# Sample attention's value products with the operands exchanged, in four 32-column parts of TensorE's array; six convolution tiles moved into prompt attention

## The chip, the cores and the metric

One core of a Trainium2 chip runs the whole program. The metric is the device time of one execution in microseconds. A core has five engines with queues of their own that work in order: TensorE (PE; its weight loads are shown apart, as PEld), VectorE (DVE), ScalarE (ACT), GpSimd (POOL) and SyncE (SP, which here only issues DMAs). They wait for each other by semaphores.

## What is computed

One inference step of a two-layer decoder trunk, for a prompt of 256 tokens and for a sample group of 8 sequences with 4 new tokens each (288 token columns together). A layer has two feed-forward blocks and, between them, an input projection whose columns feed a Mamba-2 scan (with a short convolution ahead of it) and dilated attention with three head groups. The change touches sample attention and the convolution's place. Of the reference:

```python
def dilated_attn_sample(q, k, v, kv_buf, bias_tab, dil, window):
    '''q,k,v: (b, t, h, e) new tokens; kv_buf: (b, lb, 2, h, e) cached rows'''
    k_all = jnp.concatenate([kv_buf[:, :, 0], k], axis=1)
    v_all = jnp.concatenate([kv_buf[:, :, 1], v], axis=1)
    idx = lb + jnp.arange(t)[:, None] - j[None, :] * dil      # j = 0 .. window // dil
    logits = jnp.einsum('bthe,btjhe->bthj', q, k_all[:, idx]) * ATTN_SCALE + bias
    logits = jnp.where(valid, logits, -jnp.inf)
    lse = jax.nn.logsumexp(logits, axis=-1)
    p = jnp.exp(logits - lse[..., None])
    return jnp.einsum('bthj,btjhe->bthe', p, v_all[:, idx]), lse    # the value products

conv = conv_b + sum(xbc_full[:, i:i + seqlen] * conv_w[i] for i in range(CONV_WIDTH))
xs, bmat, cmat = split_cols(jax.nn.silu(conv), ...)                 # 4096 columns = 32 tiles
```

The softmax runs over the three head groups together (the groups' outputs are weighted by their log-sums), so the kernel makes one softmax over all 544 score columns of a sample row: 448 cached keys in four tiles (128, 128, 128 and 64 keys) and 96 new ones. A row is one of 8 sequences x 4 heads x 4 tokens = 128.

## The kernel before

Token columns lie in the free dimension and features on the partitions. A **weight tile** is 128 output columns: 24 matmuls of 288 columns, three products (high x high, high x low, low x high; lines 1454 to 1456) for each of eight 128-row steps, because the weights and activations are split into two parts. Weights come in units of 256 columns (two tiles, 1 MB): SP loads a unit (line 506), ScalarE makes the high part (`high_unit`, line 681), and the low part comes from VectorE for even units (line 949) and from GpSimd for odd ones (line 1381). A unit's buffers are used again two units later, so each of these steps waits for the one two units before.

The 32 convolution tiles (`xbc`) are not worked off in a row: they are dealt out between the small steps of attention, so that TensorE has something to do while the other engines work on the softmax. How many go where is written by hand in the tuples at lines 100 to 105: 2 at the start, 10 between the key products of the eight sequences, 4 in the sample softmax, 10 between the value products, 6 in prompt attention. For each pair of tiles ScalarE copies them out of PSUM (lines 763 and 765) and applies the activation of the pair before (`xbc_silu`, lines 751 and 752); VectorE makes the low part of a weight unit and the convolution (tails at line 1115, eight steps at lines 1126 and 1129). `left` and `done` say on VectorE which pairs come before and which within prompt attention; the last pair came after it.

**Sample value products** (lines 1716 to 1734). The turned softmax weights `st` hold, for each key tile, 128 columns: 8 sequences x 16 rows. For each sequence and head pair TensorE loads the cached values as the stationary operand (128 keys x 128 value columns) and streams 8 columns of weights through it; with four key tiles and two pairs that is eight matmuls a sequence. The matmuls are plain fp32: each stands as two passes in the trace, each with its own weight load. The result is already turned: value columns on the partitions.

```python
pe.matmul(ps[:, 6 + pair, b * 8:b * 8 + 8],
          kv_in[b % KV_BUFS][0:rows_k, kt, pair * P:(pair + 1) * P],
          st[0:rows_k, kt, at:at + 8], start=False, stop=(kt == 3 and b == NB - 1))
```

The value caches (three DMAs each, lines 576 to 580) go through four buffers; SP issues the one for sequence b + 4 when sequence b's products are done (`v_used`), among the weight units. When all are done (`o_s_ready`), VectorE copies four pieces out of PSUM (line 1160), and only then (`o_s_copied`) does TensorE begin prompt attention.

**Prompt attention** has eight iterations (4 heads x 2 query blocks). In iteration n TensorE makes the scores of n + 1 (line 1747), waits for VectorE's normalised weights of n, turns them (line 1555), works one convolution tile in iterations 1 to 6, waits for ScalarE's copy of the turned weights (line 830) and makes the products (line 1764). VectorE in iteration n: weights(n), scores(n + 1) (lines 1171 to 1180), outputs(n - 1) (line 1195), and in iterations 1, 3 and 5 a convolution pair. After the loop it splits the result, does the last pair, and the tails of the convolution are turned (line 1555 again, `tails`) and copied by ScalarE (line 840); then the scan begins.

Of the kernel before, what the change touches and what calls it, by code (L numbers as in the profile page):

```python
# [20 lines left out]
ACT = mybir.ActivationFunctionType  # L21
AX = mybir.AxisListType

P = 128
# [78 lines left out]
XBC_VALUES = (2, 1, 1, 1, 2, 1, 1, 1)  # L103
XBC_PROMPT = (0, 1, 1, 1, 1, 1, 1, 0)
XBC_UNITS = 2 * PAIRS_XBC
assert XBC_START + sum(XBC_KEYS + XBC_SOFTMAX + XBC_VALUES + XBC_PROMPT) == KC
# [79 lines left out]
def trunk(nc, x_prompt, x_sample, cache_kv_w128, cache_kv_w512, cache_kv_w2048, state_conv, state_ssm,  # L186
# [123 lines left out]
    stat_s = [r(f"stat_s{n}", [P, 1]) for n in range(3)]  # L310
    r = Plan(R2)
# [40 lines left out]
    with ExitStack() as ctx:  # L352
# [65 lines left out]
        o_s_ready = sem("o_s_ready", 1)  # L418
        o_s_copied = sem("o_s_copied", 1)
# [81 lines left out]
        def _(sp):  # L501
# [28 lines left out]
            with sp.Fori(0, DEPTH) as l:  # L530
# [141 lines left out]
        def _(act):  # L672
# [50 lines left out]
            with act.Fori(0, DEPTH) as l:  # L723
# [86 lines left out]
                act.activation(st[:, 0:3, :], ps[:, 4, 0:3 * P].rearrange("p (k c) -> p k c", k=3), ACT.Copy)  # L810
                act.activation(st[0:64, 3, :], ps[0:64, 4, 3 * P:4 * P], ACT.Copy)
                act.activation(st_new[:], ps[0:TS, 5, 0:3 * P].rearrange("p (k c) -> p k c", k=3), ACT.Copy)\
                    .then_inc(pt_s_ready.sem, 1)
                for _ in range(XBC_SOFTMAX[2] + sum(XBC_VALUES)):
                    q = xbc(q)
# [129 lines left out]
        def _(dve):  # L945
# [85 lines left out]
            with dve.Fori(0, DEPTH) as l:  # L1031
# [105 lines left out]

                wait(dve, sc_s_product, l, 1)
# [13 lines left out]
                left = sum(XBC_PROMPT) // 2 + 1  # L1152
# [12 lines left out]
                wait(dve, bias_in, 0, 16 * 12)  # L1165
# [803 lines left out]
```

## Time and profile before

| | us |
|---|---|
| median of 3 runs | 2339.21 (2339.17 to 2343.5) |
| span of the profiled execution (first to last instruction) | 2337.3 |
| TensorE matmuls busy | 2141.3 (92%), 15164 instructions |
| VectorE / ScalarE / GpSimd busy | 1236.0 / 992.0 / 303.7 |
| mean granted TensorE clock | 0.937 |

The profiled execution has no time of its own beside its span; the runs' median lies 1.9 us above that span. A granted clock of 1.00 is 2.4 GHz, 0.50 is 1.2 GHz. In a row of the timeline, the first number is the start in us from the span's beginning, the second the length; `x16` are merged instructions, and `[0.94 <-DVE ...]` is the engine's idle time before it and who ended it. A matmul's length holds its way through the array, so matmuls that follow each other overlap in it: the distance from start to start is what one costs. Busy shares of TensorE say little of its speed, since a slow matmul is busy too; the granted clock of a stretch has to be read beside them.

### The profile page before, as it was taken

How to read it: one execution, taken by the hardware profiler on the slowest of the kernel's cores; microseconds unless marked ns; L12 is line 12 of the kernel's file. 1: busy time of each engine (PE TensorE's matmuls, PEld its weight loads, DVE VectorE, ACT ScalarE, POOL GpSimd, SP SyncE). 2: the span in 40 equal slices, each digit the busy share in tenths (PEclk: the TensorE clock that was granted, in tenths of full speed). 3: DMA queues.
4: the chain of work that ended last, by engine and by line, in shares of the span. 5: the costliest groups of instructions: out<-in, count | busy, mean ns of one | idle time of the engine just before them, and what ended most of it. 6: DMA issues, size and time to landing. Idle time of an engine off the chain costs nothing.

```text
span 2337.3 us, 38604 instructions
## 1 busy us (share of the span) xinstructions
PE 2141.3 (92%) x15164; PEld 2031.1 (87%) x15164; DVE 1236.0 (53%) x1940; ACT 992.0 (42%) x1137; POOL 303.7 (13%) x138
## 2 busy tenths in 40 slices
PE   7999899997999988899989999999889998879996
PEld 5999898986888887899989998899778887879996
DVE  3553544765667462554355434466656765444543
ACT  3553433434444432454255434343444445235532
POOL 2000002211000265000000000112010005630000
PEclk9999998878999999999989999897889999989998
DMA  6544454322344333354434445444224443424541
GB/s 195 165 162 162 138 162 161 118 78 90 126 139 131 120 130 132 116 163 160 148 127 162 149 151 179 140 130 131 64 81 153 140 140 108 144 91 162 163 161 56
DMA packets 258377, 317.10 MB, mean 136 GB/s; under 512 B 9182, under 2 KB 232990, under 8 KB 258154
## 3 DMA queue, kind: packets, MB, share of 16 engines
q1 hardware_dynamic: 249800, 287.94, 38.4%
q0 software_dynamic: 7776, 26.73, 3.2%
q8 instruction: 78, 1.28, 0.2%
q10 hardware_dynamic: 680, 0.80, 0.1%
q14 instruction: 43, 0.35, 0.1%
HBM read 291.46 MB, written 26.33 MB: 136 GB/s over the span
## 4 chain that ended last, share of the span: by engine, by line
PE 74%; DVE 6%; ACT 5%; PEld 5%; issue 3%; POOL 2%; DVEq 1%; DMA 1%; SPq 0%; PEldq 0%; ACTq 0%; POOLq 0%
PE ps L1454 20%; PE ps L1456 19%; PE ps L1455 19%; PE ps L1555 4%; ACT w_hi L681 3%; POOL w_lo L1381 2%; PE ps L1876 2%; DVE w_lo L949 1%; PEld ps L1454 1%; PEld ps L1730 1%; PE ps L1539 1%; PEld ps L1456 1%; PEld ps L1455 1%; PE ps L1822 1%; PE ps L1676 1%
## 5 line engine op out<-in xcount | busy, mean ns | idle before, releaser
L1454 PE MATMUL ps<-u_hi,w_hi 128*128 128x288 f32 x2736 | 854.7, 312 | 50.5 <-DVE u_lo L976 39.8
L1455 PE MATMUL ps<-u_lo,w_hi 128*128 128x288 f32 x2736 | 838.2, 306 | 0.0
L1456 PE MATMUL ps<-u_hi,w_lo 128*128 128x288 f32 x2736 | 835.1, 305 | 0.0
L949 DVE TENSOR_TENSOR w_lo<-w_raw,w_hi 128x2048 fp32r<-128x2048 f32 x196 | 449.2, 2292 | 582.7 <-ACT w_hi L681 582.6
L681 ACT ACTIVATE w_hi<-w_raw 128x2048 fp32r<-128x2048 f32 x249 | 476.5, 1914 | 651.7 <-PE ps L1456 629.7
L1454 PEld LDWEIGHTS ps<-u_hi,w_hi 128*128 128x128 f32 x2736 | 543.8, 199 | 63.8 <-issue 60.7
L1455 PEld LDWEIGHTS ps<-u_lo,w_hi 128*128 128x128 f32 x2736 | 545.3, 199 | 0.0
L1456 PEld LDWEIGHTS ps<-u_hi,w_lo 128*128 128x128 f32 x2736 | 545.1, 199 | 0.0
L1381 POOL TENSOR_TENSOR w_lo<-w_raw,w_hi 128x2048 fp32r<-128x2048 f32 x53 | 244.5, 4615 | 485.3 <-ACT w_hi L681 485.3
L1454 PE MATMUL ps<-h_hi,w_hi 128*128 (+1 forms) x704 | 208.4, 296 | 14.7 <-DVE w_lo L949 14.7
L1456 PE MATMUL ps<-h_hi,w_lo 128*128 (+1 forms) x704 | 207.4, 295 | 0.0
L1455 PE MATMUL ps<-h_lo,w_hi 128*128 (+1 forms) x704 | 207.3, 294 | 0.0
L1454 PEld LDWEIGHTS ps<-h_hi,w_hi 128*128 128x128 f32 x704 | 132.0, 188 | 17.4 <-DVE w_lo L949 11.5
L1455 PEld LDWEIGHTS ps<-h_lo,w_hi 128*128 128x128 f32 x704 | 132.1, 188 | 0.0
L1456 PEld LDWEIGHTS ps<-h_hi,w_lo 128*128 128x128 f32 x704 | 132.0, 188 | 0.0
L1418 POOL DMA_DIRECT2D out_dram<-kv_p x6 | 4.1, 681 | 852.5 <-DVE kv_s L1108 852.3
L1129 DVE SCALAR_TENSOR_TENSOR acc<-flat,conv_wt,acc 128x312 f32<-128x312 f32 x192 | 104.5, 586 | 7.3
L681 ACT ACT_TABLE_LOAD x45 | 57.7, 1283 | 72.7 <-DMA w_raw<-in_ffn_w_dram 72.7
L1454 PE MATMUL ps<-y_hi,w_hi 128*128 128x288 f32 (+1 forms) x256 | 79.0, 309 | 9.7 <-POOL w_lo L1381 9.7
L763 ACT ACTIVATE flat<-ps 128x32 f32<-128x32 f32 x64 | 12.6, 197 | 163.6 <-PE ps L1456 163.6
L1455 PE MATMUL ps<-y_lo,w_hi 128*128 128x288 f32 (+1 forms) x256 | 77.5, 303 | 0.0
L1456 PE MATMUL ps<-y_hi,w_lo 128*128 128x288 f32 (+1 forms) x256 | 77.5, 303 | 0.0
(270 smaller groups left out, 2639.9 us busy)
## 6 DMA issues: line engine op xcount, KB each, us to landing
w_raw<-in_ffn_w_dram SPq DMA_DIRECT2D x128, 1024.0 KB, 5.0
w_raw<-in_w_in_dram SPq DMA_DIRECT2D x82, 1024.0 KB, 5.4
h<-in_state_ssm_dram SPq DMA_DIRECT2D x32, 512.0 KB, 4.7
out_dram<-h POOLq DMA_DIRECT2D x32, 512.0 KB, 3.9
w_raw<-in_w_ssd_out_dram SPq DMA_DIRECT2D x16, 1024.0 KB, 4.9
kv_in<-in_cache_kv_w_dram SPq DMA_DIRECT2D x32, 256.0 KB, 4.0
w_raw<-in_w_o_dram SPq DMA_DIRECT2D x8, 1024.0 KB, 4.9
w_raw<-in_ffn_w_dram SPq DMA_DIRECT2D x8, 512.0 KB, 3.5
```

The source lines that it names most:

```text
L681: act.activation(w_hi[s][:], raw[s][:], ACT.Copy).then_inc(hi_ready[s].sem, 1)
L949: dve.tensor_tensor(w_lo[s][:], raw[s][:], w_hi[s][:].bitcast(F32), ALU.subtract)\
L1129: last = dve.scalar_tensor_tensor(out=dst, in0=src, scalar=tap, in1=dst, op0=ALU.mult, op1=ALU.add)
L1381: pool.tensor_tensor(w_lo[s][:], raw[s][:], w_hi[s][:].bitcast(F32), ALU.subtract)\
L1454: pe.matmul(out, wh, hi, start=first, stop=False)
L1455: pe.matmul(out, wh, lo, start=False, stop=False)
L1456: return pe.matmul(out, wl, hi, start=False, stop=last)
L1539: last = pe.matmul(ps[:, 0, 0:T], ones, full[:, k, :], start=(k == 0), stop=(k == KD - 1))
L1555: return pe.transpose(out, src, square[0:p, 0, 0:p])
L1676: pe.matmul(ps[0:rows_k, 0, at:at + 8], k_t[b % 2][:, pair, kt * P:kt * P + rows_k], q_diag[:, 2 * g + pair, b, :], start=True, stop=True)
L1730: last = pe.matmul(ps[:, 6 + pair, b * 8:b * 8 + 8], kv_in[b % KV_BUFS][0:rows_k, kt, pair * P:(pair + 1) * P], st[0:rows_k, kt, at:at + 8 ...
L1876: last = pe.matmul(ps[:, 3, at:at + OFF_W], h0_t[:, b, :], fc[:, TP + b * NT:TP + b * NT + OFF_W], start=True, stop=True)
```

## The change

Sample value products: for each sequence and key tile the softmax weights are now the stationary operand (32 columns) and the cached values of all four heads stream through (256 columns). Sequence n of a group of four writes to partitions 32n to 32n + 31 of one PSUM bank, that is, it uses the n-th 32-column part of the array. There are two turns of four sequences each, with four convolution tiles between them. A sequence has only 16 weight rows, so two sequences share a part: sequence n fills columns 0 to 15, sequence n + 4 columns 16 to 31, and the other half is zero (`p_wide` is cleared by VectorE ahead of the softmax and filled by ScalarE in six copies where there were three). The products with the new tokens' values exchange operands too (3 matmuls of 256 columns where there were 6 of 64). The result has rows on the partitions, so VectorE copies it to `o_rows`, TensorE turns it in two transposes, and VectorE takes the four pieces from there; the products keep all heads against all value columns, and the copies pick the matching ones. TensorE no longer waits for these copies before the first scores of prompt attention, but before iteration 1's products.

Order: 4 convolution tiles instead of 10 between the value products, and 12 instead of 6 in prompt attention (two in each of iterations 0 to 5, none in 6 and 7). VectorE makes convolution pairs 9 to 15 in iterations 0 to 6. SP issues the last four value caches one after the other, behind weight unit 11 and ahead of unit 12.

```diff
-XBC_VALUES = (2, 1, 1, 1, 2, 1, 1, 1)
-XBC_PROMPT = (0, 1, 1, 1, 1, 1, 1, 0)
+XBC_VALUES = 4
+XBC_PROMPT = (2, 2, 2, 2, 2, 2, 0, 0)
+XBC_AHEAD = (KC - sum(XBC_PROMPT)) // 2 - 1
@@ SP
-                for count in XBC_VALUES:
-                    while n < min(tiles // 2 + 4, XBC_UNITS):
-                        xbc(n)
-                        n += 1
-                    if b < 2 * NB:
-                        cache(b)
-                        b += 1
-                    tiles += count
+                while n < tiles // 2 + 4:
+                    xbc(n)
+                    n += 1
+                while b < 2 * NB:
+                    cache(b)
+                    b += 1
@@ ScalarE
-                act.activation(st[:, 0:3, :], ps[:, 4, 0:3 * P]..., ACT.Copy)
-                act.activation(st[0:64, 3, :], ps[0:64, 4, 3 * P:4 * P], ACT.Copy)
-                act.activation(st_new[:], ps[0:TS, 5, 0:3 * P]..., ACT.Copy)
+                for n in range(2):
+                    own, rows_b = slice(16 * n, 16 * n + 16), slice(4 * n, 4 * n + 4)
+                    act.activation(p_wide[:, 0:3, rows_b, own], ps[:, 4, 0:3 * P]...[:, :, rows_b], ACT.Copy)
+                    act.activation(p_wide[0:64, 3, rows_b, own], ps[0:64, 4, 3 * P:4 * P]...[:, rows_b], ACT.Copy)
+                    last = act.activation(st_new[:]...[:, :, :, n], ps[0:TS, 5, 0:3 * P]...[:, :, n], ACT.Copy)
@@ VectorE
+                wait(dve, scores_t_ready, l, 1)
+                dve.memset(p_wide[:], 0.0)
                 wait(dve, sc_s_product, l, 1)
...
-                for n in range(done, XBC_UNITS - left):
+                for n in range(done, XBC_AHEAD):
                     xbc(n)
                 wait(dve, o_s_ready, l, 1)
-                for pair in range(2):
-                    for half in range(2):
-                        h = slice(64 * half, 64 * half + 64)
-                        src = ps[h, 6 + pair, 0:64].rearrange("p (b c) -> p b c", b=NB)
-                        last = dve.tensor_copy(attn[h, pair, TP:T].rearrange("p (b q) -> p b q", q=NT),
-                                               src[:, :, NT * half:NT * half + NT])
-                last.then_inc(o_s_copied.sem, 1)
+                dve.tensor_copy(o_rows[:], ps[:, 6, 0:256]).then_inc(o_s_taken.sem, 1)
...
                 scores(0)
+                wait(dve, o_s_turned, l, 1)
+                for pair in range(2):
+                    for half in range(2):
+                        h = slice(64 * half, 64 * half + 64)
+                        src = ps[h, 7, pair * P:(pair + 1) * P].rearrange("p (b n c) -> p n b c", b=4, n=2)
+                        at = NT * (2 * pair + half)
+                        last = dve.tensor_copy(attn[h, pair, TP:T].rearrange("p (n b q) -> p n b q", n=2, b=4),
+                                               src[:, :, :, at:at + NT])
+                last.then_inc(o_s_copied.sem, 1)
                 for n in range(2 * HPG):
                     weights(n)
...
-                    if n % 2 and n < 2 * HPG - 1:
-                        xbc(XBC_UNITS - left + n // 2)
+                    if XBC_AHEAD + n < XBC_UNITS:
+                        xbc(XBC_AHEAD + n)
                 outputs(2 * HPG - 1)
                 split(ao_hi[:], ao_lo[:], attn[:]).then_inc(attn_ready.sem, 1)
-                xbc(XBC_UNITS - 1)
@@ TensorE
-                for pair in range(2):
-                    for g in range(NG):
-                        rhs = st_new[:, g, :].rearrange("p (b x c) -> p b x c", b=NB, x=2)[:, :, pair, :]
-                        pe.matmul(ps[:, 6 + pair, 0:64], kv_s[:, g, 1, pair * P:(pair + 1) * P], rhs,
-                                  start=(g == 0), stop=False)
-                for b in range(NB):
-                    for _ in range(XBC_VALUES[b]):
-                        q = xbc(q)
-                    wait(pe, cache_in[b % KV_BUFS], l, 48 * ((NB + b) // KV_BUFS + 1))
...
+                for g in range(NG):
+                    pe.matmul(ps[:, 6, 0:256], st_new[:, g, :], kv_s[:, g, 1, :], start=(g == 0), stop=False)
+                for turn_n in range(2):
+                    if turn_n:
+                        for _ in range(XBC_VALUES):
+                            q = xbc(q)
+                    for n in range(4):
+                        wait(pe, cache_in[n], l, 48 * (3 + turn_n))
+                    for kt in range(4):
+                        rows_k = P if kt < 3 else 64
+                        for n in range(4):
+                            last = pe.matmul(ps[32 * n:32 * n + 32, 6, 0:256], p_wide[0:rows_k, kt, 4 * turn_n + n, :],
+                                             kv_in[n][0:rows_k, kt, :], start=False, stop=(turn_n == 1 and kt == 3))
+                            if kt == 3:
+                                last.then_inc(v_used.sem, 1)
                 pe.drain().then_inc(o_s_ready.sem, 1)
-                wait(pe, o_s_copied, l, 1)
...
                 scores(0)
+                wait(pe, o_s_taken, l, 1)
+                for pair in range(2):
+                    last = turn(ps[:, 7, pair * P:(pair + 1) * P], o_rows[:, pair * P:(pair + 1) * P])
+                last.then_inc(o_s_turned.sem, 1)
                 for n in range(2 * HPG):
                     if n + 1 < 2 * HPG:
                         scores(n + 1)
+                    if n == 1:
+                        wait(pe, o_s_copied, l, 1)
                     mix(n)
```

## Rows read from the trace of the kernel before

**Rows 1.** The page: chain that ended last, by line; issue to landing of a cache's DMA.
```profile
PE ps L1454 20%; PE ps L1456 19%; PE ps L1455 19%; PE ps L1555 4%; ACT w_hi L681 3%; POOL w_lo L1381 2%; PE ps L1876 2%; DVE w_lo L949 1%; PEld ps L1454 1%; PEld ps L1730 1%; PE ps L1539 1%; PEld ps L1456 1%; PEld ps L1455 1%; PE ps L1822 1%; PE ps L1676 1%
...
kv_in<-in_cache_kv_w_dram SPq DMA_DIRECT2D x32, 256.0 KB, 4.0
```

**Rows 2.** Stretches: us; busy PE, PEld, DVE, ACT, POOL; clock; DMA share; GB/s.
```profile
434.80:497.80 63.00, 62.89 (x380) 62.11 (x380) 38.50 (x53) 19.03 (x38) 13.91 (x3) 0.78 0.41 130
497.80:562.60 64.80, 52.00 (x300) 45.30 (x301) 42.59 (x93) 30.68 (x54) 9.09 (x2) 0.82 0.17 51
1578.50:1641.50 63.00, 62.89 (x380) 62.09 (x380) 38.48 (x53) 19.03 (x38) 13.92 (x3) 0.78 0.41 130
594.83:596.92 2.09, 2.09 (x18) 1.29 (x17) 0.86 (x4) 0.00 (x0) 0.00 (x0) 0.50 0.00 0
516.30:519.70 3.40, 3.40 (x24) 2.97 (x23) 2.99 (x8) 0.69 (x2) 0.00 (x0) 1.00 0.25 87
531.70:547.62 15.92, 13.88 (x87) 12.56 (x87) 11.27 (x25) 8.91 (x15) 0.00 (x0) 0.89 0.22 68
```

**Rows 3.** Timeline of TensorE: new tokens' products, two tile matmuls, a burst, the next tile.
```profile
434.83 1.55 PE L1720 MATMUL ps<-st_new,kv_s 32*128 32x64 f32 x12 [0.53 <-ACT st_new L812]
...
441.12 0.29 PE L1454 MATMUL ps<-u_hi,w_hi 128*128 128x288 f32 x1
441.25 0.29 PE L1455 MATMUL ps<-u_lo,w_hi 128*128 128x288 f32 x1
...
444.31 2.13 PE L1730 MATMUL ps<-st,kv_in 128*128 128x8 f32 x16
446.37 0.40 PE L1454 MATMUL ps<-u_hi,w_hi 128*128 128x288 f32 x1
```

**Rows 4.** Timeline of VectorE and ScalarE: a copy within SBUF, a copy of turned weights.
```profile
434.31 0.46 ACT L812 ACTIVATE st_new<-ps 32x384 f32<-32x384 f32 x1
...
586.94 0.29 DVE L1234 COPY four<-flat 128x256 f32<-128x256 f32 x1
```

**Rows 5.** Timeline of TensorE in the scan: fp32 passes, whole array, halves, row quarters.
```profile
572.75 1.88 PE L1822 MATMUL ps<-a_tri,square 128*128 128x512 f32 x4
...
580.31 1.09 PE L1849 MATMUL ps<-dec,xdt 128*64 128x128 f32 x16
...
594.83 2.09 PE L1884 MATMUL ps<-b_diag,xdte_s 32*128 32x256 f32 x16
```

**Rows 6.** Timeline of SP and GpSimd: two caches' first DMAs, a low part.
```profile
402.52 0.34 SPq L576 DMA_DIRECT2D kv_in<-in_cache_kv_w_dram  x1
...
404.47 0.35 SPq L576 DMA_DIRECT2D kv_in<-in_cache_kv_w_dram  x1
...
436.99 4.77 POOL L1381 TENSOR_TENSOR w_lo<-w_raw,w_hi 128x2048 fp32r<-128x2048 f32 x1 [14.06 <-ACT w_hi L681]
```

**Rows 7.** Timeline of TensorE in prompt attention, up to the scan's start.
```profile
503.87 0.90 PE L1555 MATMUL ps<-square,sc_p 128*128 128x128 f32 x3
...
517.11 0.55 PE L1555 MATMUL ps<-square,sc_p 128*128 128x128 f32 x3
...
522.44 0.87 PE L1555 MATMUL ps<-square,sc_p 128*128 128x128 f32 x6
...
527.89 1.56 PE L1747 MATMUL ps<-qkv 64*128 64x256 f32 x6
532.48 0.78 PE L1555 MATMUL ps<-square,sc_p 128*128 128x128 f32 x3 [3.04 <-DVE sc_p L1188]
...
562.63 5.67 PE L1555 MATMUL ps<-square,tails 128*27 128x128 f32 x32 [2.04 <-DVE tails L1115]
571.29 0.63 PE L1555 MATMUL ps<-square,flat 128*128 128x128 f32 x4 [2.99 <-ACT conv_out L840]
```

**Rows 8.** Timeline of VectorE: steps of the convolution, beside GpSimd's low part and alone.
```profile
437.26 4.85 DVE L1129 SCALAR_TENSOR_TENSOR acc<-flat,conv_wt,acc 128x312 f32<-128x312 f32 x1
...
544.58 3.14 DVE L1129 SCALAR_TENSOR_TENSOR acc<-flat,conv_wt,acc 128x312 f32<-128x312 f32 x6
```

More of the change, by code:

```diff
@@ L102 @@
 XBC_SOFTMAX = (1, 2, 1)
-XBC_VALUES = (2, 1, 1, 1, 2, 1, 1, 1)
-XBC_PROMPT = (0, 1, 1, 1, 1, 1, 1, 0)
+XBC_VALUES = 4
+XBC_PROMPT = (2, 2, 2, 2, 2, 2, 0, 0)
 XBC_UNITS = 2 * PAIRS_XBC
-assert XBC_START + sum(XBC_KEYS + XBC_SOFTMAX + XBC_VALUES + XBC_PROMPT) == KC
+assert XBC_START + sum(XBC_KEYS + XBC_SOFTMAX + XBC_PROMPT) + XBC_VALUES == KC
+XBC_AHEAD = (KC - sum(XBC_PROMPT)) // 2 - 1
 SIDE_TILES = 3 * G
@@ L310, in trunk @@
     stat_s = [r(f"stat_s{n}", [P, 1]) for n in range(3)]
+    r = Plan(R2 + 16384 + 2176)
+    p_wide = r("p_wide", [P, 4, NB, 2 * HPG * NT])
+    assert r.now <= R2 + 16384 + 2 * 3584
+    o_rows = place("o_rows", [P, 256], at=R2 + 16384)
     r = Plan(R2)
@@ L809, in _ @@
                 wait(act, pt_s_turned, l, 1)
-                act.activation(st[:, 0:3, :], ps[:, 4, 0:3 * P].rearrange("p (k c) -> p k c", k=3), ACT.Copy)
-                act.activation(st[0:64, 3, :], ps[0:64, 4, 3 * P:4 * P], ACT.Copy)
-                act.activation(st_new[:], ps[0:TS, 5, 0:3 * P].rearrange("p (k c) -> p k c", k=3), ACT.Copy)\
-                    .then_inc(pt_s_ready.sem, 1)
-                for _ in range(XBC_SOFTMAX[2] + sum(XBC_VALUES)):
+                for n in range(2):
+                    own, rows_b = slice(16 * n, 16 * n + 16), slice(4 * n, 4 * n + 4)
+                    act.activation(p_wide[:, 0:3, rows_b, own],
+                                   ps[:, 4, 0:3 * P].rearrange("p (k b c) -> p k b c", k=3, b=NB)[:, :, rows_b], ACT.Copy)
+                    act.activation(p_wide[0:64, 3, rows_b, own],
+                                   ps[0:64, 4, 3 * P:4 * P].rearrange("p (b c) -> p b c", b=NB)[:, rows_b], ACT.Copy)
+                    last = act.activation(st_new[:].rearrange("p g (b n c) -> p g b n c", b=4, n=2)[:, :, :, n],
+                                          ps[0:TS, 5, 0:3 * P].rearrange("p (g n b c) -> p g n b c", g=NG, n=2, b=4)
+                                          [:, :, n], ACT.Copy)
+                last.then_inc(pt_s_ready.sem, 1)
+                for _ in range(XBC_SOFTMAX[2] + XBC_VALUES):
                     q = xbc(q)
@@ L1716, in _ @@
                 wait(pe, pt_s_ready, l, 1)
-                for pair in range(2):
-                    for g in range(NG):
-                        rhs = st_new[:, g, :].rearrange("p (b x c) -> p b x c", b=NB, x=2)[:, :, pair, :]
-                        pe.matmul(ps[:, 6 + pair, 0:64], kv_s[:, g, 1, pair * P:(pair + 1) * P], rhs,
-                                  start=(g == 0), stop=False)
-                for b in range(NB):
-                    for _ in range(XBC_VALUES[b]):
-                        q = xbc(q)
-                    wait(pe, cache_in[b % KV_BUFS], l, 48 * ((NB + b) // KV_BUFS + 1))
-                    for pair in range(2):
-                        for kt in range(4):
-                            rows_k = P if kt < 3 else 64
-                            at = b * 16 + pair * 8
-                            last = pe.matmul(ps[:, 6 + pair, b * 8:b * 8 + 8],
-                                             kv_in[b % KV_BUFS][0:rows_k, kt, pair * P:(pair + 1) * P],
-                                             st[0:rows_k, kt, at:at + 8], start=False, stop=(kt == 3 and b == NB - 1))
-                    last.then_inc(v_used.sem, 1)
+                for g in range(NG):
[13 more added lines that the diff above has]
+                                last.then_inc(v_used.sem, 1)
                 pe.drain().then_inc(o_s_ready.sem, 1)
-                wait(pe, o_s_copied, l, 1)
                 def scores(n):
```

3 lines of the change are left out of this document (2 added, 1 removed).

## The prediction

> **What bounds the kernel now.** I read the page's chain of waits first: at its head stand the three products of every weight tile on TensorE, 20 + 19 + 19 = 58% of the way to the last instruction [rows 1]. So a stretch is worth what TensorE's order takes in it, and I cut the change's part of a layer into stages. In the table of stretches [rows 2] the value products of sample attention with the ten convolution tiles between them take 63.0 us; TensorE is busy for 62.9 of them, but at a granted clock of 0.78. Prompt attention takes 64.8 us at 0.82, and TensorE is idle for 12.8 of these. The second layer's value stage is the same to 0.1 us, so I work out one layer and double it.
>
> In TensorE's instructions the reader should see two things. A burst of value products (eight matmuls of 8 columns, 16 passes) takes 2.06 us from its first start to the next tile's [rows 3], and there are eight bursts in a layer. And the clock drops: at 1.00 (2.4 GHz) the matmuls of a tile start 0.133 us apart, so 24 take 3.2 us [rows 3]. A mean of 0.78 over 63 us, with the low level at 0.50 (1.2 GHz), is 2 x (1 - 0.78) x 63 = 27.7 us at the low level, of which half, 13.9 us, is lost; 1.7 us a burst. Check: 10 tiles x 3.2 + 1.5 (new tokens' products) + 8 x 2.06 + 13.9 = 63.9, against 63.0 read.
>
> **The change part by part (one layer).**
>
> *Front of the stage.* A clear of p_wide (1024 numbers a partition) is put on VectorE ahead of the softmax of the sample scores. VectorE is late there, and ScalarE's exponential, the transposes and the copies of the weights all follow it; so it costs its full length. The trace has no clear of this size: a 256-wide copy takes 0.29 us [rows 4], so between 0.3 (the clear as short as that) and four times that, 1.2. A longer instruction pays its start only once, and a clear reads nothing; I take 0.7, the middle. ScalarE copies the turned weights in six pieces of half the size where it had three; TensorE waits for them. A piece of 384 takes 0.46 us [rows 4]; three more cost between 0 and 0.8; 0.2. Sum: +0.9.
>
> *The products.* New tokens: three matmuls of 256 columns instead of six of 64. The pass of a plain fp32 matmul: four of 512 columns take 1.88 us [rows 5], 0.43 each and 0.16 at the end; so 0.213 for 256 columns, two passes a matmul, 6 x 0.213 + 0.16 = 1.44. They took 1.47 (434.83 to the next tile): 0.
> Cache rows: 32 matmuls, 64 passes of 256 columns, in four 32-column parts, 16 matmuls a turn. The trace has no quarter of columns, but two neighbours. Sixteen passes of 128 columns on two 64-column halves take 1.09 us [rows 5]: eight passes a half of 0.107 are 0.86, one after the other it would be 1.7; the halves run side by side. Sixteen passes of 256 columns on four 32-row parts take 2.09 us [rows 5] at a clock of 0.50 [rows 2], where a pass is 0.427: four a part are 1.71, one after the other 6.8. All four run side by side. So a turn is 8 passes a part x 0.213 + 0.16 = 1.87 us; it can't be less, and one after the other it is 7.0. I take 1.87, as both rows do. 16.5 - 3.7 = 12.8 us go.
> The Trainium skill (TensorE: Matmul & The Clock Gate, "Part 3: Packing small matmuls — row/col tiling") gives a measured gain of 3.07 for four row parts, not four. By it a turn would be about 2.4 us (an estimate: 32 x 0.213 / 3.07 + 0.16), and the sum 2 us later; the row of four row parts shows four.
>
> *The clock.* Eight bursts of 8-column work become two of 256-column work. I keep one drop of 1.7 us in this stage (0 to 3.5): of the 13.9 us, 12.2 come back.
>
> *A wait that is added.* The second turn needs all four of its caches, and TensorE's queue behind that wait holds everything up to prompt attention. SP issues them only after a weight panel that waits for GpSimd's conversion, which ends at 441.8 [rows 6], 0.9 later now. One cache takes SP 1.95 us (402.52 to 404.47) [rows 6], so the last is issued 7.8 us after about 443.5, at 451.3, and lands in 3 to 4 us (median 4.0 [rows 1]): near 454.8. TensorE is there at 434.8 + 0.9 + 1.4 + 1.9 + 12.8 + 1.7 = 453.5. I take a wait of 1.0 (0 to 3). The panel queued behind the caches feeds tiles four later; no cost.
>
> Value stage after: 1.4 + 1.9 + 12.8 + 1.7 + 1.0 + 1.9 = 20.7, and 0.9 ahead of it.
>
> *Prompt attention, six more tiles.* Lead: from 497.8 to the first transposes at 503.87, 6.1 us [rows 7]. The scores no longer wait for the copies out of PSUM (-0.9). The new copy of o_rows and the two transposes go beside the scores; the four small copies, which stood ahead of the scores, now lie in VectorE's wait for ScalarE's exponential. If they don't, the 0.9 is lost again. The conversion of weight unit 11 on GpSimd now falls here, and beside one a VectorE instruction took 4.85 us [rows 8], as long as the conversion itself [rows 6], where six others took 3.14 together [rows 8]: +1.2 (0 to 4). Lead 6.4.
> Six iterations: with one tile an even one took 517.11 to 522.44, 5.33 us, and an odd one 522.44 to the end of the scores at 529.45, 7.01 [rows 7]. With a second tile 8.53 and 10.21; three of each, 56.2. Is VectorE hidden below that? Two iterations with one convolution hold 11.3 us of its work (531.70 to 547.62 [rows 2]); a second convolution adds 4.1 (3.14 for six of its eight steps [rows 8], 1.0 for the other two and the tails), so 15.4, and up to 4.6 of a GpSimd conversion: 20.0 against TensorE's 18.7. So late by 0 to 1.3 us in each of three pairs; 1.1 in all. The moved tiles take ScalarE's copies, conversions and activations along: 8.9 us in those two iterations [rows 2]; a second weight unit at most doubles it, 17.8, still below 18.7. Their panels stay in SP's order, now one an iteration, each issued a whole iteration ahead of its use: no cost. The stalls of 3.0 us that stood ahead of the transposes [rows 7] go: there VectorE's convolution was late, now the second tile covers it. What is late next is the end of the loop.
> Clock: after the sparse lead 2.5 us lost (1.7 to 5).
> Tail, from the scores of iteration 7 on: no tile is left, and weights(7) stand on VectorE behind the score work and a copy, all three 3.4 us in an iteration of before (516.30 to 519.70 [rows 2]), behind the rest of a GpSimd conversion (1.5, estimate: it starts some 2.5 us after the last tile) and the convolution (4.1): 9.0. Then transposes, ScalarE's copy and the products, 3.8 (as much as an odd iteration has without its tile, 7.01 - 3.2), 2.0 to the tails' transposes and 5.7 for these (562.63 [rows 7]), and 0.7 to the scan: 21.2. The last convolution and its activation, which stood after the loop (ScalarE's copies held the scan until 571.29 [rows 7]), are inside now; that gain is in the 0.7, which was 3.0.
> Prompt part after: 6.4 + 56.2 + 1.1 + 2.5 + 21.2 = 87.4; before, 497.8 to 571.29, 73.5.
>
> **Sum.** Before 63.0 + 73.5 = 136.5 a layer; after 0.9 + 20.7 + 87.4 = 109.0. 27.5 less, 55.0 for two layers. The profiled span is 2337.3; 2282.3 after it. The median of the runs, 2339.2, is 1.9 above the span, for what lies around it: 2284.
>
> **Rivals.** *The parts take turns.* If the four column parts run one after the other, a turn is 7.0 us: 5.1 more, four times, 20.5: 2305. For it: no row has four column parts, and two passes of one matmul need the same part. Against: both neighbours run side by side. 0.10.
> *VectorE sets the loop.* Every pair fully blocked beside GpSimd (3.9 for 1.1), the lead's block 4 for 1.2, and the convolutions' own waits for ScalarE's activation, some 2: 7.6 a layer, 2299. For it: one late instruction of 4.85 us; against: GpSimd has a conversion only in every other iteration. 0.12.
> *The clock stays low in the loop.* Slower than before: between its tiles each iteration has 2 to 3.7 us of short matmuls, as long as the bursts after which the clock fell. If TensorE is at 1.2 GHz through the six iterations, 56.2 becomes 56.2 x 0.24 / 0.133 = 101 (288 columns at 1.2 GHz are 0.24 us), 45 more against 2.5 counted: 15 a layer slower, 2369. It decides from 61% of the loop at the low level. Against: the stretch 531.70 to 547.62 with one tile an iteration is at 0.89 [rows 2], and the change puts more dense work into it. 0.03.
> *All of it hides.* No drop in the value stage, no cache wait, no block: 5 a layer less, 2274. 0.10.
>
> **How the numbers follow.** The forecast of 2284 has 0.65, with a range of its own of 2276 to 2294 (ends of the small terms, not all at once). The range for 8 in 10 takes in the hidden case and both slower-than-forecast ones, with a little for unlisted waits: 2266 to 2308. A measurement tells 0.2%, 4.7 us, from no change. Faster: forecast, hidden case, serial parts, VectorE, 0.97 by the cases; I keep 0.04 back for what I haven't seen: 0.93. Slower 0.05, same 0.02.
>
> **What would show it.** Right: a turn's 32 passes in some 1.9 us; the value stage near 21 us with at most one or two stretches at 0.50; TensorE's idle time in the loop moved to the lead and the last two iterations. Wrong: a turn of 7 us; a wait for a cache ahead of the second turn over 3 us; transposes in iterations 1 to 5 that wait for VectorE by over 2 us each; a clock under 0.7 in the loop.

## Result: 2261.4 us, 78.5 less than before

| | before | after |
|---|---|---|
| median of 4 runs, us | 2339.95 (2339.17 to 2343.5) | 2261.41 (2257.15 to 2262.91) |
| span of the profiled execution, us | 2337.3 | 2260.4 |
| mean granted TensorE clock | 0.937 | 0.958 |

The ratio is 0.967, with an interval of 0.965 to 0.969. I had forecast 2284 and a range down to 2266: the direction and most of the mechanism held, the gain was larger.

To see where it came from I cut both executions at the same instructions: the first new-token product, the scan's first transposes, the scan's first head products (the row after these transposes) and its last state product, in both layers. The first table is the kernel before, the second the changed one. Columns: stretch, length; busy time of TensorE, its weight loads, VectorE, ScalarE, GpSimd (with instructions); granted clock, DMA share, GB/s.

```profile
434.83:571.29 136.46, 120.56 (x712) 111.97 (x713) 87.50 (x169) 54.41 (x101) 23.00 (x5) 0.80 0.30 94
571.76:777.79 206.03, 200.09 (x1595) 177.24 (x1593) 136.36 (x422) 95.57 (x160) 19.30 (x24) 0.98 0.42 139
777.79:1578.53 800.74, 736.23 (x5236) 717.88 (x5236) 388.81 (x370) 341.69 (x306) 102.48 (x29) 0.95 0.44 142
1578.53:1715.13 136.60, 120.42 (x712) 111.78 (x713) 87.49 (x169) 54.41 (x101) 23.01 (x5) 0.80 0.30 94
1715.60:1924.59 208.99, 203.20 (x1595) 179.89 (x1593) 136.37 (x422) 95.46 (x160) 19.33 (x24) 0.96 0.41 136
1924.59:2337.30 412.71, 358.79 (x2519) 348.91 (x2519) 191.91 (x167) 165.07 (x117) 85.02 (x20) 0.94 0.38 125
```

```profile
434.74:540.06 105.32, 90.58 (x645) 80.52 (x645) 80.47 (x170) 64.90 (x109) 22.91 (x5) 0.90 0.38 118
540.52:741.73 201.21, 195.42 (x1595) 173.52 (x1593) 136.26 (x422) 95.46 (x160) 19.29 (x24) 1.00 0.44 144
741.73:1537.13 795.40, 730.09 (x5237) 711.44 (x5237) 388.09 (x371) 341.56 (x309) 102.40 (x29) 0.96 0.44 143
1537.13:1642.63 105.50, 90.41 (x644) 80.35 (x645) 80.46 (x170) 64.88 (x109) 22.91 (x5) 0.90 0.38 118
1643.10:1844.29 201.19, 195.40 (x1595) 173.50 (x1593) 136.26 (x422) 95.47 (x160) 19.33 (x24) 1.00 0.44 144
1844.29:2260.40 416.11, 362.05 (x2520) 352.19 (x2519) 193.52 (x167) 165.04 (x117) 85.00 (x20) 0.94 0.37 124
```

| stretch | measured | forecast |
|---|---|---|
| up to layer 0's stage | -0.1 | +0.9 (front) |
| the changed stage, layers 0 and 1 | -31.1, -31.1 | -28.4 each |
| the two scans | -4.8, -7.8 | 0 |
| between (with layer 1's front), and the end | -5.3, +3.4 | +0.9, 0 |
| sum | -76.8 | -55.0 |

So 62.2 us come from the stage that the change touches, 5.4 more than forecast. 12.6 come, in these two executions, from the two scans, in which not one instruction differs (1595 TensorE rows in all four): only the clock column does, 1.00 against 0.98 and 0.96.

Inside layer 0's stage, the timeline of TensorE in the changed kernel (start, length, instruction, count; in brackets the idle time before it and who ended it):

```profile
429.87 0.98 PE L1568 MATMUL ps<-square,sc_s 128*128 128x128 f32 x7 [1.82 <-DVE sc_s L1163]
434.74 1.56 PE L1731 MATMUL ps<-kv_s,st_new 32*128 32x256 f32 x6 [0.68 <-ACT st_new L821]
436.22 2.07 PE L1741 MATMUL ps<-kv_in,p_wide 128*32 128x256 f32 x32
438.22 0.40 PE L1467 MATMUL ps<-u_hi,w_hi 128*128 128x288 f32 x1
...
452.96 2.07 PE L1741 MATMUL ps<-kv_in,p_wide 128*32 128x256 f32 x32 [1.68 <-DMA kv_in<-in_cache_kv_w_dram]
455.24 0.93 PE L1755 MATMUL ps<-qkv 64*128 64x128 f32 x6 [0.21 <-issue]
456.88 1.56 PE L1755 MATMUL ps<-qkv 64*128 64x256 f32 x6 [0.34 <-DVE sc_p L1180]
459.25 0.90 PE L1568 MATMUL ps<-square,sc_p 128*128 128x128 f32 x3 [0.82 <-DVE sc_p L1194]
...
488.35 0.87 PE L1568 MATMUL ps<-square,sc_p 128*128 128x128 f32 x6 [0.32 <-DVE sc_p L1194]
...
517.56 0.55 PE L1568 MATMUL ps<-square,sc_p 128*128 128x128 f32 x3
519.51 0.87 PE L1772 MATMUL ps<-pt_p,kv_p 128*64 128x128 f32 x6 [1.41 <-ACT pt_p L841]
526.38 1.54 PE L1568 MATMUL ps<-square,sc_p 128*128 128x128 f32 x6 [6.00 <-DVE sc_p L1194]
528.83 2.82 PE L1772 MATMUL ps<-pt_p,kv_p 128*64 128x128 f32 x12 [0.90 <-ACT pt_p L841]
533.49 5.68 PE L1568 MATMUL ps<-square,tails 128*27 128x128 f32 x32 [1.84 <-DVE attn_lo L972]
540.06 0.63 PE L1568 MATMUL ps<-square,flat 128*128 128x128 f32 x4 [0.90 <-ACT conv_out L851]
```

A turn's 32 passes take 2.00 us from their start to the next tile (436.22 to 438.22). Where the kernel before had stalls of 3.04 us [rows 7] and 2.05 us (at 548.41) ahead of the loop's transposes, the loop now waits 0.32 and 0.31, and the idle time lies in iterations 6 and 7, with a last stall of 6.00.

### The profile page after: what moved, and what is told of

It reads as the page before. It is cut to its first block, busy times and chain, and to the rows that moved or that the text cites. A ratio compares the mean times of both kernels' runs of the same rounds, so it can differ in the third digit from the quotient of the medians.

```text
span 2260.4 us, 38368 instructions
## 1 busy us (share of the span) xinstructions
PE 2063.5 (91%) x15028; PEld 1951.5 (86%) x15028; DVE 1223.6 (54%) x1944; ACT 1012.9 (45%) x1159; POOL 303.3 (13%) x138
## 4 chain that ended last, share of the span: by engine, by line
PE 72%; issue 11%; DVE 6%; ACT 4%; POOL 3%; DMA 1%; DVEq 1%; SPq 1%; POOLq 0%; ACTq 0%
PE ps L1467 19%; PE ps L1469 19%; PE ps L1468 19%; PE ps L1568 4%; POOL w_lo L1394 3%; ACT w_hi L686 2%; PE ps L1890 2%; DVE w_lo L960 2%; PE ps L1552 1%; PE ps L1836 1%; PE ps L1545 1%; PE ps L1898 1%; PE ps L1863 1%; PE ps L1772 1%; DMA w_raw<-in_ffn_w_dram 1%
## 5 line engine op out<-in xcount | busy, mean ns | idle before, releaser
L1467 PE MATMUL ps<-u_hi,w_hi 128*128 128x288 f32 x2736 | 833.5, 305 | 52.2 <-DVE u_lo L987 39.8
L1468 PE MATMUL ps<-u_lo,w_hi 128*128 128x288 f32 x2736 | 819.4, 299 | 0.0
L1469 PE MATMUL ps<-u_hi,w_lo 128*128 128x288 f32 x2736 | 816.4, 298 | 0.0
L1467 PEld LDWEIGHTS ps<-u_hi,w_hi 128*128 128x128 f32 x2736 | 525.0, 192 | 64.5 <-issue 59.9
L1469 PEld LDWEIGHTS ps<-u_hi,w_lo 128*128 128x128 f32 x2736 | 526.9, 193 | 0.0
L1468 PEld LDWEIGHTS ps<-u_lo,w_hi 128*128 128x128 f32 x2736 | 526.4, 192 | 0.0
L1469 PE MATMUL ps<-h_hi,w_lo 128*128 (+1 forms) x704 | 207.4, 295 | 0.0
L1890 PEld LDWEIGHTS ps<-flat,h_t 128*128 128x128 f32 x512 | 59.9, 192 | 14.7 <-ACT h_t L907 14.7
```

The costliest lines, as they stand in the source:

```text
L1467: pe.matmul(out, wh, hi, start=first, stop=False)
L1468: pe.matmul(out, wh, lo, start=False, stop=False)
L1469: return pe.matmul(out, wl, hi, start=False, stop=last)
L1890: last = pe.matmul(ps[:, 3, at:at + OFF_W], h0_t[:, b, :], fc[:, TP + b * NT:TP + b * NT + OFF_W], start=True, stop=True)
```

## The experiments

**The swap alone (e1) and the tiles alone (e2).** In e1 the changed products stand with ten tiles between the turns and six in prompt attention; in e2 the old bursts with four tiles among them and twelve in prompt attention. VectorE's and SP's order follow.

```diff
-XBC_VALUES = 4                              # e1, on the changed kernel
-XBC_PROMPT = (2, 2, 2, 2, 2, 2, 0, 0)
+XBC_VALUES = 10
+XBC_PROMPT = (0, 1, 1, 1, 1, 1, 1, 0)
-XBC_VALUES = (2, 1, 1, 1, 2, 1, 1, 1)       # e2, on the kernel before
-XBC_PROMPT = (0, 1, 1, 1, 1, 1, 1, 0)
+XBC_VALUES = (1, 0, 1, 0, 1, 0, 1, 0)
+XBC_PROMPT = (2, 2, 2, 2, 2, 2, 0, 0)
```

> The changed value products with the old placement of the convolution tiles (ten between the two turns, six in prompt attention, VectorE's pairs and SP's order of panels and caches as before). Theory A: the eight 8-column bursts are what dropped the clock, so the swap alone brings the instructions and the clock: value stage 63.0 to some 38.3 (1.6 + 2 x 2.0 + 10 x 3.27), front +1.1, lead -2: about -25.6 a layer, 2288 us. Theory B: the clock comes back because the six tiles make prompt attention dense, the swap saves only the instructions (12.8 a layer, less 1.1 in front): 2316 us with a value stage still at about 0.8 of the clock. If the scan's half-clock stretches of the kernel before are missing here too, up to 15 us less in both.

> The old value products (eight bursts) with the six tiles moved: four tiles among the bursts (after the caches of sequences 0, 2, 4 and 6), two in each of iterations 0 to 5 of prompt attention, VectorE's pairs as in the changed kernel. Theory A: only the idle time of prompt attention is won, about 6 us a layer, and the value stage stays slow (clock at or under 0.7): 2327 us. Theory B: the clock comes back with the tiles' move: 2301 us.

Measured: 2301.8 and 2319.8 us, against 2340.9 of the kernel before, measured beside them (0.983, 0.980 to 0.986; 0.991, 0.988 to 0.994). By the whole time e1 lies between the theories, so the stretches have to decide. First e1: value products up to prompt attention's first scores, the lead, the whole stage, the scan. Then e2: value products, the stage.

```profile
435.47:474.41 38.94, 37.97 (x311) 34.75 (x311) 35.15 (x46) 16.91 (x36) 14.06 (x3) 1.00 0.58 183
474.41:482.06 7.65, 4.39 (x14) 2.84 (x14) 6.45 (x19) 5.04 (x9) 0.00 (x0) 0.70 0.43 138
435.47:549.27 113.80, 93.29 (x644) 82.86 (x645) 87.92 (x170) 54.44 (x101) 23.15 (x5) 0.91 0.37 116
550.16:763.27 213.11, 207.31 (x1594) 183.25 (x1593) 136.37 (x422) 95.54 (x160) 18.95 (x24) 0.94 0.40 131
```

```profile
432.02:476.35 44.33, 43.39 (x237) 42.55 (x237) 17.85 (x29) 10.87 (x20) 8.76 (x2) 0.68 0.36 113
432.02:563.04 131.02, 117.74 (x712) 109.24 (x713) 80.23 (x169) 64.99 (x109) 22.98 (x5) 0.79 0.30 95
```

Theory A holds in the stage: with ten tiles and two turns the value products take 38.9 us (38.3 expected) at a clock of 1.00; with bursts and four tiles they stay at 0.68. The swap alone shortens layer 0's stage by 22.7 us (136.46 to 113.80), the tiles alone by 5.4 (to 131.02), both together by 31.1: 3.0 more than the sum. The lead (from prompt attention's first scores to its first transposes) accounts for it: 7.65 us in e1 against 4.01 in the changed kernel (455.24 to 459.25), because in e1 VectorE's copy of `o_rows` stands behind a convolution pair and TensorE waits 3.26 us for it. And each of e1's scans takes 213.1, 12 more than the changed kernel's, for the same instructions: that is why its whole time gains so little.

**Bursts put back (e3, e5).** Behind each of the four tiles between the turns, a burst of eight 8-column matmuls into an unused bank; in e5 with different loads and two of the eight on 64 rows, as the old products had them.

```diff
                             q = xbc(q)
+                            for n in range(8):                       # e3
+                                pe.matmul(ps[:, 7, 8 * n:8 * n + 8], qkv[:, 6, 0:P], q_diag[:, 0, n, :],
+                                          start=True, stop=True)
+                            for n in range(8):                       # e5
+                                rows_k = P if n % 4 < 3 else 64
+                                pe.matmul(ps[:, 7, 8 * n:8 * n + 8], qkv[0:rows_k, 6 + n % 6, 0:P],
+                                          q_diag[0:rows_k, n % 6, n, :], start=True, stop=True)
```

> The changed kernel with four bursts added, one behind each of the four tiles between the turns: eight matmuls of 8 columns on query data into an unused PSUM bank. Theory A: each costs its own 2.06 us and a drop of the clock of 1.7, less the 1.7 us wait for the caches that they cover: 8.2 + 6.8 - 1.7 = 13.3 a layer over the changed kernel, 2288 us, with two or more half-clock stretches between 438 and 465 us. Theory B: no drop of the clock, 6.5 a layer, 2274 us.

> As the run with four bursts added, but each burst made like one of the kernel before: eight matmuls of 8 columns with eight loads of different data, two of them on 64 rows only. Without 64-row matmuls a burst took 1.70 us and the clock stayed at 1.00. Theory A2: the longer burst (2.06 us) is what the clock fell on; half-clock stretches appear between 438 and 462 us, and from the new tokens' products to the first scores of prompt attention it takes 26 us and more by every stretch's 1.7. Theory B: the clock stays; 20.5 + 4 x 2.06 - 1.7 = 27.0 with no stretch. The whole time depends on the scan's stretches too (2270 to 2295), so the stage decides.

Measured: 2284.6 and 2295.4 us. From the new tokens' products to the first scores, e3 with one burst and the tile behind it, and then e5 with its two half-clock stretches:

```profile
435.88:461.63 25.75, 25.53 (x231) 22.66 (x231) 17.02 (x26) 10.49 (x20) 6.17 (x2) 1.00 0.61 195
...
442.67 1.85 PE L1737 MATMUL ps<-q_diag,qkv 128*128 128x8 f32 x16
444.37 0.38 PE L1467 MATMUL ps<-u_hi,w_hi 128*128 128x288 f32 x1
```

```profile
435.70:465.90 30.20, 29.99 (x230) 26.81 (x231) 16.98 (x26) 10.76 (x20) 6.42 (x2) 0.89 0.52 166
...
450.40:453.80 3.40, 3.40 (x17) 3.40 (x16) 3.33 (x5) 0.57 (x2) 0.00 (x0) 0.50 0.64 215
457.20:460.70 3.50, 3.50 (x17) 3.50 (x16) 0.00 (x0) 0.00 (x0) 0.00 (x0) 0.51 0.05 14
```

e3 contradicts theory A as I had put it: its bursts take 1.70 us (442.67 to the tile at 444.37) and the clock stays at 1.00. Its whole time alone, near A's 2288, would have misled: the profiled execution, at 2294.4 the longest of four (the others took 2283.0 to 2285.8), met 20 and 24 us of half clock in the scans. In e5 a burst takes 2.06 us, as in the kernel before [rows 3], and after two of the four the clock falls: 30.2 us, within 0.3 of 20.5 + 8.2 - 1.7 + 2 x 1.7. So short columns alone did not do it here.

The traces show what makes a burst longer. Passes on 128 rows start 0.112 us apart in e3, e5 and the kernel before alike, whether the loads change or not. Around a 64-row matmul four such steps take 0.63 us in place of 0.45, and two of these make the 0.36 us. Changing loads alone didn't drop the clock either: the key products of the kernel before come in bursts of sixteen 8-column passes as well, with changing loads and none on 64 rows, and behind those that stand alone between tiles (1.85 us at 410.65 and at 1554.36) it stayed at 1.00; of the six in a layer with transposes right behind them, two met a drop. Whether the fall then goes with the 64-row matmuls themselves or with the length of the burst isn't taken apart, and why two of four drop the clock in e5 where each of the eight did before stays open.

**One part after the other (e4).** The same matmuls, all key tiles of one sequence before the next sequence's.

```diff
-                    for kt in range(4):
-                        for n in range(4):
+                    for n in range(4):
+                        for kt in range(4):
```

> The changed kernel with the 16 matmuls of a turn in another order: all four key tiles of one sequence, that is of one column part, and then the next part. If TensorE works queue neighbours side by side only where they are on different parts, a turn takes some 6 to 7 us in place of 2.0: four turns, +16 to +20 us over the changed kernel, 2278 to 2281. If later matmuls pass earlier ones of another part, or if a pass of 32 columns is short by itself, nothing changes: 2261.

Measured: 2289.6 us (0.978, 0.975 to 0.981). The turn, and what follows it:

```profile
437.02 7.90 PE L1741 MATMUL ps<-kv_in,p_wide 128*32 128x256 f32 x32
...
444.85 0.40 PE L1467 MATMUL ps<-u_hi,w_hi 128*128 128x288 f32 x1
```

7.83 us a turn against 2.00: the four parts run side by side only where queue neighbours are on different parts, and then almost four-fold (3.9). The Trainium skill (TensorE: Matmul & The Clock Gate, "Part 3: Packing small matmuls — row/col tiling") says that matmuls are strictly first in, first out; this run agrees. Its measured 3.07 for four row parts is not what four column parts gave here. The stage grew by 10.1 (115.42), as 2 x 5.83 less the wait for the caches; the rest of the 28 us is layer 1's scan, 210.5 in place of 201.2.

**The changed kernel once more (e6).** No edit.

> The changed kernel unchanged, once more. Its first profile had no half-clock stretch in either scan, the kernel before had five, others of these runs had none to eight. Theory C1: whether the scan meets them depends only on where the change leaves the work, so a repeat has none again and 2257 to 2263 us. Theory C2: it is chance from one execution to the next: stretches in the scan in some executions, and times up to 15 us longer.

Measured: 2265.1 us (2261.7 to 2266.7) against 2348.4 of the kernel before, which was slower beside it too: 0.965 (0.963 to 0.968), as in the first measurement. Both scans:

```profile
540.10:741.34 201.24, 195.44 (x1595) 173.54 (x1593) 136.36 (x422) 95.55 (x160) 19.32 (x24) 1.00 0.44 144
1646.00:1847.24 201.24, 195.44 (x1595) 173.54 (x1593) 136.37 (x422) 95.54 (x160) 19.36 (x24) 1.00 0.44 144
```

None again, as C1 has it. The Trainium skill (same page, "Part 1: The HAM clock gate (the "warmup" mystery)") calls the slow start of one kernel variable from run to run; for the scan, the two profiles of this kernel do not differ. But C2 is not out: a profile shows one execution, this one the fastest of four, and the four executions of e3 went from 2283.0 to 2294.4 us at mean granted clocks from 0.953 down to 0.949. So the half-clock time does change from one execution to the next; how much of that lies in the scans, the single profiles can't tell.

**The scan a little later (e9).** One of ScalarE's copies of the tails made twice.

```diff
                     wait(act, tails_turned, l, n + 1)
+                    if n == 7:
+                        for _ in range(1):
+                            act.activation(conv_out[:, n * 512:(n + 1) * 512], ps[0:27, n, :], ACT.Copy)
+                            act.drain()
```

> The changed kernel with the last of ScalarE's eight copies of the tails made twice, so that the scan begins some 0.9 us later in each layer and nothing else moves. In the profiles so far the scan met no half-clock stretch where it began 2.05 to 2.43 us after the last one before it (five times), and two to four where it began 2.79 or 6.2 to 6.6 after it (six times). Theory C1: its place against the stretches decides; at 2.4 + 0.9 = 3.3 it meets them again: 1.8 for the copies and 3 to 5 us a layer more, 2268 to 2274. Rival: only the work decides, which is unchanged: 1.8 more, 2263.

Measured: 2276.2 us (2272.2 to 2278.3; 0.973, 0.970 to 0.977), above the expected 2268 to 2274 and far from the rival's 2263. TensorE's wait ahead of the scan is 1.51 in place of 0.90, so the scan moved by less than the 0.9 that was meant. Its two scans, and the full-clock stretch from the last half-clock one to the start of layer 1's:

```profile
540.66:741.90 201.24, 195.44 (x1595) 173.54 (x1593) 136.37 (x422) 95.55 (x160) 19.34 (x24) 1.00 0.44 144
1650.20:1857.60 207.40, 201.60 (x1595) 178.77 (x1593) 136.37 (x422) 95.55 (x160) 19.37 (x24) 0.97 0.42 140
...
1646.80:1649.74 2.94, 1.42 (x13) 1.14 (x12) 0.00 (x0) 2.61 (x5) 0.00 (x0) 1.00 0.02 5
```

Layer 0 began 2.73 us after its stretch and met none; layer 1 began 2.94 after and met 13.7 us of half clock, 6.2 us longer. Over all 14 profiles with 28 scans: 10 that began 2.1 to 2.73 us after the last half-clock stretch met none; all 15 that began 2.8 us or more after it met 10 to 26 us; the three at 2.04 to 2.07 met 0, 6.8 and 13.7 (the expectation had overlooked the last two). A scan takes 201.2 us plus some 0.46 of the half-clock time in it. So the place where a scan starts goes with its half-clock time, and e9 moved one in one of its two layers. That the place alone decides is not shown: the three at 2.04 to 2.07 speak against it, and each kernel but one has a single profile.

**Three repairs (e7, e8, e10, e11) and another spread (e12).**

```diff
 # e7: VectorE, weights of iteration 7 ahead of the last convolution pair
-                    weights(n)
+                    if n < 2 * HPG - 1:
+                        weights(n)
...
+                    if n == 2 * HPG - 2:
+                        weights(n + 1)
                     if XBC_AHEAD + n < XBC_UNITS:
 # e8: the clear behind the row maxima
-                dve.memset(p_wide[:], 0.0)
                 wait(dve, sc_s_product, l, 1)
...
+                dve.memset(p_wide[:], 0.0)
                 wait(dve, exp_s_ready, l, 1)
 # e10: e7, and the caches ahead of weight unit 11; e11: e10 and e8
-                while n < tiles // 2 + 4:
+                while n < tiles // 2 + 3:
 # e12: e10, and
-XBC_PROMPT = (2, 2, 2, 2, 2, 2, 0, 0)
+XBC_PROMPT = (2, 2, 2, 2, 2, 1, 1, 0)
```

> The changed kernel with VectorE's normalised weights of iteration 7 ahead of the last convolution pair and not behind it. Theory D: TensorE's 6.0 us of idle time ahead of the last transposes is VectorE's convolution; the weights come 3.4 us earlier (they wait for ScalarE's exponential only, which ends at 521.8), and the tails, ScalarE's copies and the scan with them: 6.8 us less in both layers, 2254.6. Rival: the convolution, now late, holds the tails or the scan instead, and nothing is won: 2261.

> The changed kernel with the clear of p_wide moved to where VectorE waits for ScalarE's exponential of the sample scores (it waits 0.9 us there, the clear took 0.91). Theory E: the front of the stage loses its 0.9 us a layer: TensorE's wait ahead of the turn of the sample scores goes from 1.82 back to about 0.9; 2259.6. Rival: the exponential is ready earlier too, so that the clear is late there: no gain.

> The changed kernel with VectorE's weights of iteration 7 ahead of the last convolution pair, and SP's last four caches ahead of weight unit 11. The caches then don't wait for the panel that waits for GpSimd: TensorE's wait of 1.7 us ahead of the second turn goes, and 3.6 us in the tail: 10.6 us in both layers, 2251 to 2254 where the scan meets no stretch, up to 10 more where it does. Rival for the caches: unit 11, now later, holds iteration 1 as long.

> As the run before, and with the clear of p_wide in VectorE's wait: 1.0 a layer less, 12.6 in both layers under the changed kernel, 2249 to 2252 where the scan meets no stretch, up to 10 more where it does.

> As the run with weights and caches, with the prompt tiles as (2, 2, 2, 2, 2, 1, 1, 0): one tile of iteration 5 goes to iteration 6, where TensorE still waits 1.4 us for ScalarE and 2.4 for VectorE. If iteration 5 then waits no more than 1.2 us for VectorE (its work of an iteration is some 8 us, TensorE's with one tile 6.9), 2 us a layer are won: 2248 to 2250, by the scan up to 10 more. Rival: VectorE, which has the last convolution later, holds outputs and tails as long: no gain over the run with weights and caches.

| | us | ratio to before | layer 0's stage | scans |
|---|---|---|---|---|
| changed, repeated (e6) | 2265.1 | 0.965 (0.963 to 0.968) | | 201.2, 201.2 |
| e7 | 2257.1 | 0.961 (0.959 to 0.963) | 102.1 | 204.4, 201.2 |
| e8 | 2268.3 | 0.966 (0.963 to 0.969) | | 207.5, 207.5 |
| e10 | 2256.6 | 0.964 (0.961 to 0.968) | 102.4 | 201.3, 201.3 |
| e11 | 2259.2 | 0.966 (0.962 to 0.969) | 102.4 | 201.2, 207.4 |
| e12 | 2271.8 | 0.971 (0.968 to 0.974) | 106.4 | 207.4, 201.2 |

e6 to e8 were measured side by side, and so were e9 to e12. No repeat of the changed kernel stands beside e9 to e12, so these compare with it only by their ratios. e7 does what was expected: in its VectorE timeline the weights (line 1194) now stand ahead of the convolution (1140), and TensorE's 6.00 us became 2.37.

```profile
523.77 0.62 DVE L1194 TENSOR_SCALAR sc_p<-sc_p,stat_p 128x768 f32<-128x768 f32 x1
...
525.27 3.14 DVE L1140 SCALAR_TENSOR_TENSOR acc<-flat,conv_wt,acc 128x312 f32<-128x312 f32 x6
```

Its four runs (2253.8 to 2260.8) all lie below the four of the repeat (2261.7 to 2266.7): the best of these kernels that can be told from the changed one. e8's clear is hidden as meant (TensorE's wait 0.83 for 1.82, a gain of 1.0 a layer), and in the profiled execution both scans then take 6.2 us more: a repair that is right in its place and shows no gain in the sum. The wait in e8, and layer 0's scan (layer 1's took 207.46):

```profile
427.07 0.98 PE L1568 MATMUL ps<-square,sc_s 128*128 128x128 f32 x7 [0.83 <-DVE sc_s L1163]
```

```profile
536.71:744.18 207.47, 201.68 (x1595) 178.87 (x1593) 136.37 (x422) 95.45 (x160) 19.29 (x24) 0.97 0.43 140
```

In e10 the wait for the caches goes: the second turn starts 16.5 us after the new tokens' products in place of 18.2. Yet the stage is no shorter than e7's. What was won is lost again in the lead:

```profile
461.91 0.90 PE L1571 MATMUL ps<-square,sc_p 128*128 128x128 f32 x3 [3.06 <-DVE sc_p L1194]
```

TensorE waits 3.06 us ahead of the first transposes in place of 0.82, because unit 11's conversions now come later: ScalarE's stands in front of its exponential, and VectorE's scaling of the weights took 1.89 us beside GpSimd's (457.08 to 461.58) in place of 0.48. The half-clock stretch there is also twice as long (457.9 to 464.7). e11 has the same wait, 2.72. So e10 and e11 both came out above what was expected, and they can't be told from e7, from each other or, by their ratios, from the changed kernel. In e12 the rival came true: the last convolution now waits for ScalarE, and the tails 4.85 us for VectorE.

## Why the forecast was 23 us too high

The mechanism was right. The turn took 2.00 us (1.87 forecast), side by side; the value stage 20.50 (20.7); six iterations 58.3 (59.8 with their clock and VectorE terms); the wait in front of the last weights 8.8 from the end of the loop (9.0). Three of the four rivals are out: the parts taking turns (a turn would be 7.8), VectorE setting the loop (0.32 and 0.31 us of waits), the low clock in it (0.97 from 459.25 to 517.56). *All of it hides* came nearest: no drop in the value stage and no block in the lead came as it had them, but there was a cache wait, and its 2274 is still 13 too high.

**The step that failed is the sum.** "27.5 less, 55.0 for two layers" took everything outside the stage as unchanged. The instructions were; the clock in them was not. The two scans gave 12.6 us, and the remaining stretches another 3.8 against the forecast: 16.4 of the 22. There too it was mostly the clock: up to layer 0's stage TensorE was at half clock for 30.7 us in place of 34.1, from layer 0's scan to layer 1's stage for 64.9 in place of 78.5, and at the end for 53.6 in place of 46.8. I had read the clock only in the stage that the change rewrites. Why the clock of the untouched stretches changed stays open; for the scans the runs show no more than that it goes with where they begin.

**In the stage, 2.7 us a layer.** Its terms, in the order of the prediction:

- Front (ahead of the stage's first row, so not in the 2.7): the clear took 0.91 (0.7 taken, 0.3 to 1.2 allowed), TensorE's wait ahead of the turned scores went from 0.81 to 1.82, and the wait for ScalarE's copies from 0.53 [rows 3] to 0.68: 1.16 for 0.9. The clear in the changed kernel, and TensorE's wait in the kernel before:

```profile
425.59 0.91 DVE L1150 MEMSET p_wide<- 128x1024 f32 x1 [0.16 <-issue]
```

```profile
430.12 0.98 PE L1555 MATMUL ps<-square,sc_s 128*128 128x128 f32 x7 [0.81 <-DVE sc_s L1150]
```

- Clock in the value stage: the drop that I kept (1.7) didn't come; it is at 1.00 throughout. The wait for the caches was 1.68 for 1.0, and the new tokens' products, the turns and the tiles took 0.8 more than their terms. These cancelled, so that 20.50 lies so near 20.7 is luck.
- Lead 4.0, not 6.4, the largest error. I started from the lead before, 6.1, without seeing that its matmuls ran at half clock: the drop behind the last burst (at 495.59) begins at 498.52 and lies in the lead, so with the bursts it went too. The same two groups of scores, before:

```profile
498.65 1.65 PE L1747 MATMUL ps<-qkv 64*128 64x128 f32 x6 [0.94 <-DVE attn L1160]
501.01 2.92 PE L1747 MATMUL ps<-qkv 64*128 64x256 f32 x6 [0.71 <-DVE sc_p L1174]
```

  They take 0.93 and 1.56 now: 2.1 us. The two transposes of `o_rows`, which I had put beside the scores, cost 0.8. And the 1.2 us for VectorE's block beside GpSimd didn't come. The conversion lay where I had put it, but the copy out of PSUM beside it took 0.43:

```profile
453.66 4.52 POOL L1394 TENSOR_TENSOR w_lo<-w_raw,w_hi 128x2048 fp32r<-128x2048 f32 x1 [12.11 <-ACT w_hi L686]
```

```profile
455.22 0.43 DVE L1168 COPY o_rows<-ps 128x256 f32<-128x256 f32 x1 [1.66 <-PEq L1745]
```

  There was luck in it: the convolution ended 0.11 us before the conversion began and the scaling of the weights began 0.53 after it ended. In e10, where the conversion came later, this block did come.
- Loop: 1.4 us lost to one half-clock stretch at 459 (2.5 forecast; the first iteration took 10.02 us, the next two even ones 8.6 without their waits), 0.6 us of waits for VectorE (1.1).
- Tail 22.5 for 21.2: VectorE's part was right, but TensorE ran at half clock there, so the last transposes and products took 1.5 us more.

```profile
520.60:537.70 17.10, 8.57 (x39) 6.96 (x40) 10.10 (x31) 6.41 (x11) 0.98 (x1) 0.50 0.19 61
```

Of the prediction's signs, all of the right ones came, and none of the wrong ones.

## What to carry to other kernels

Price a change in its stage, and then look at the granted clock of every stage behind it: in e9 a scan that nobody had touched began half a microsecond later behind the last half-clock stretch and took 6 us more, and in the change itself two scans took 5 and 8 us less. So judge an edit of 1 us by its own stretch in the trace, and the whole time only together with the clock of the rest. When matmuls are packed into parts of the array, let neighbours in the queue be on different parts.

## What was not expected of the hardware

- Four 32-column parts give 2.00 us where the same 32 passes, part by part, take 7.83; the order of the queue is the whole difference.
- Bursts of sixteen 8-column passes that took 1.70 us between tiles left TensorE at 2.4 GHz; bursts of 2.06 us, two of their eight matmuls on 64 rows, brought it to 1.2 GHz after each of eight (before) and two of four (e5, in both layers).
- The scan's half-clock time was between 0 and 26.2 us for identical instructions; the two profiles of the changed kernel both had none.
- VectorE beside a GpSimd conversion isn't always held up: in the changed kernel a copy out of PSUM took 0.43 us within one (453.66 to 458.18), a copy of the tails within SBUF 1.56 us at 520.07 within another (517.06 to 521.58); with none beside it, at 433.44, it took 0.18. In e10 a scaling within SBUF took 1.89 us beside one, and 0.48 in the changed kernel with none.
